# An encoder layer on one core: tokens laid out by the host with the depth on the rows, and the first three units opened side by side

## The chip, the cores and the metric

The kernel runs on one core of a Trainium2 chip. The metric is the device time of one execution in microseconds; lower is better. The host's work on the inputs before the launch is not part of it.

## What is computed

One layer of a streaming encoder (model width 1024) for 512 prompt tokens and 64 sample tokens, 576 in all, which share the weights. Cut to what matters here:

```python
def token_mixer(x, w_in, ...):
    (hq, hf, hi, hg, aq, ak, av, iq, ik, iw, g_hg, g_att) = split_in(einsum('btd,dc->btc', x, w_in))
    o_hg  = hgrn2(hq, hf, hi)                      # gated linear recurrence, chunks of 64
    o_att = dsa(aq, ak, av, iq, ik, iw)            # attention over keys that a light indexer (iq, ik, iw) chooses
    merged = sigmoid(g_hg) * (y_hg @ w_br_hg) + sigmoid(g_att) * (o_att @ w_br_att)
    return merged @ w_out
x = LN1(alpha * x + token_mixer(x));  x = LN2(alpha * x + hier_moe(x))   # 16 experts, two per token
```

All inputs are float32. The change touches the first columns of the product `x @ w_in` alone: those of `iq`, the indexer's queries (256 columns).

## The kernel before

The program is five instruction streams (SyncE for loads, TensorE, ScalarE, VectorE, GpSimd), ordered by semaphores written out by hand.

**Products in three passes.** A float32 operand is split into a high part (`fp32r`, a copy by ScalarE) and a low part (the value less the high part, by VectorE). A product is three matmuls into one PSUM bank: high x high, high x low, low x high. The tokens are held transposed, depth on the 128 rows: `x_hi` and `x_lo` are 128 x 8 x 576, eight depth tiles (KD = 8) of all 576 tokens.

**Groups and units.** The columns of `w_in` are worked off in groups of 256. SyncE loads group g into one of two slots of `w_raw` (`load_group`), ScalarE cuts its high part (`cut`, L1325), VectorE its low part (`low_part`, L1792). Each group serves several units: a unit is 128 columns for 288 tokens (half of them), 8 depth tiles x 3 passes = 24 matmuls of 288 columns (`chunk`, L868). Units go round three PSUM banks (BANKS = 3): unit n waits until unit n - 3 was evacuated, and ScalarE's `evacuate` (L1361) waits for the unit's last matmul and copies the bank to SBUF. Group 0 (`iq`) has units 0 to 3, group 1 (`ik`, 68 columns wide) units 4 and 5, then come the forget gates, and so on. The loop over units (`for n in range(NU)`) is TensorE's backbone up to the output projection: indexer scores, the recurrence's steps and the attention are inserted between its matmuls.

**The opening.** SyncE issues, in this order: the identity, three token tiles of 128 tokens (tokens on the rows), weight group 0, the fourth tile and the half tile of the sample, group 1, the indexer's cached keys twice, then four constants, the recurrence's state, and the groups that follow. TensorE transposes the tiles (`transpose_x`, L807), eight 128 x 128 transposes each, into PSUM; ScalarE copies them to `x_hi` (`x_high`, L1369), VectorE subtracts for `x_lo` (L1798). Units 0 and 1 are done by `first_unit` (L824), pass by pass, so that the first pass of unit 0 needs three token tiles only; unit 2 is the first of the ordinary form. On ScalarE the order is: five `x_high` with `cut(0)` in between, `cut(1)`, then

```python
act.wait_ge(s_const, 80)     # identity, reset, pairs, small, normw have landed (16 each)
```

and the loop with the evacuations. SyncE runs far ahead: it waits only before group 2 and 3, until the group two before was cut.

**Later stages.** Branch projections, output projection, layer norm, routing (with token tiles of the first layer norm transposed on the semaphore `s_tx`, which also counts the opening's five tiles), 16 experts, final layer norm.

Of the kernel before, what the change touches and what calls it, by code (L numbers as in the profile page):

```python
# [6 lines left out]
F32 = mybir.dt.float32  # L7
# [3 lines left out]
ALU = mybir.AluOpType  # L11
# [3 lines left out]
P = 128  # L15
D = 1024
# [156 lines left out]
def encoder_layer(nc, x_prompt, x_sample, cache_k, cache_v, cache_idx_k, state_hgrn, w_in, hg_norm_w,  # L173
# [24 lines left out]
    with ExitStack() as ctx:  # L198
# [85 lines left out]
        xtok_area = Area(mixer_end)  # L284
        xtok = xtok_area("xtok", [P, NT, D])
# [160 lines left out]
        turned_x = [ppf[0], ppf[1], pwf[0], pwf[1], ppf[1]]  # L446

# [4 lines left out]

        s_x = [sem(f"s_xin{i}") for i in range(NT)]
# [135 lines left out]
        for g, (kind, _, _) in enumerate(groups):  # L589
            landed[g % RAW] += 32 if kind == "branch" else 16  # L590
            raw_need.append(landed[g % RAW])
# [20 lines left out]
        def _(sp):  # L612
            xp = x_prompt[0].rearrange("(i p) d -> i p d", p=P)
# [32 lines left out]
            for g in range(2, NG):  # L646
                if units[opens[min(g, OUT0 - 1)]][1] == "br":
                    break
                load_group(g)
# [92 lines left out]
            sp.wait_ge(s_tx, 2 * NT)  # L742
# [55 lines left out]
        def _(pe):  # L798
            pe.wait_ge(s_const, 16)

            def transpose_x(i):
                pe.wait_ge(s_x[i], 16)
                if i == NT - 1:
                    pe.wait_ge(s_xl, 2)
                r = ROWS[i]
                for k in range(KD):
                    mm = pe.transpose(turned_x[i][:, k * P:k * P + r], xtok[0:r, i, k * P:(k + 1) * P], ident[0:r, 0:r])  # L807
                mm.then_inc(s_tx, 1)

            def first_unit(half):  # L810

                bank = pp[:, half, 0:HT]
                at, end = half * HT, (half + 1) * HT
                tiles = 3 if half == 0 else NT
                pe.wait_ge(s_wh, 1)
                pe.wait_ge(s_xh, tiles)
                pe.wait_ge(s_xl, 1)
                for y, (lw, rx) in enumerate(((wh, xh), (wh, xl), (wl, xh))):
                    if y == 1:
                        pe.wait_ge(s_xl, tiles)  # L820
                    if y == 2:
                        pe.wait_ge(s_wl, 1)
                    for k in range(KD):
                        mm = pe.matmul(bank, lw[:, 0, k, 0:P], rx[:, k, at:end], start=(y == 0 and k == 0), stop=(y == 2 and k == KD - 1))  # L824
                mm.then_inc(s_full[half], 1)
# [46 lines left out]
            def index_transposes():  # L872

                pe.wait_ge(s_kic, 32)
# [437 lines left out]
        def _(act):  # L1312
# [54 lines left out]
            def x_high(i):  # L1367
                act.wait_ge(s_tx, i + 1)
                act.activation(xh[:, :, i * P:i * P + ROWS[i]], turned_x[i].rearrange("p (k t) -> p k t", k=KD)[:, :, 0:ROWS[i]],  # L1369
                               ACT.Copy).then_inc(s_xh, 1)  # L1370
# [169 lines left out]
            for n in range(BR0):  # L1540
# [3 lines left out]
                if n == unit_of["hf", 0, 0]:  # L1544
                    act.wait_ge(s_xl, NT)
# [37 lines left out]
            def x1_copy(i):  # L1583
                act.wait_ge(s_tx, NT + i + 1)
# [197 lines left out]
        def _(dve):  # L1782
# [12 lines left out]
            for i in range(NT):  # L1795
                at, end = i * P, i * P + ROWS[i]
                dve.wait_ge(s_xh, i + 1)
                dve.tensor_tensor(xl[:, :, at:end], turned_x[i].rearrange("p (k t) -> p k t", k=KD)[:, :, 0:ROWS[i]],  # L1798
                                  xh[:, :, at:end].bitcast(F32), ALU.subtract).then_inc(s_xl, 1)
                if i == 3:  # L1800
                    low_part(0)
# [507 lines left out]
            def last_normal():  # L2309
# [3 lines left out]
                dve.wait_ge(s_tx, 2 * NT)  # L2313
# [115 lines left out]
            for i in range(NT):  # L2429
                r = ROWS[i]  # L2430
                dve.wait_ge(s_tx, 2 * NT + i + 1)
# [40 lines left out]
_INS = ("x_prompt", "x_sample", "cache_k", "cache_v", "cache_idx_k", "state_hgrn", "w_in", "hg_norm_w",  # L2472
# [25 lines left out]
```

## Time and profile before

| | us |
|---|---|
| median of 3 runs | 792.02 |
| lowest, highest | 791.45, 792.83 |
| span of the profiled execution (first to last instruction) | 789.8 |
| TensorE busy in it | 725.2 (92%) |
| mean granted TensorE clock | 0.966 |

The profiled execution is known by its span; no time of its own with what lies around the span is given, and the median of the runs is 2.2 us above it. In the views, times count from the span's start, L12 is line 12 of the kernel, PE is TensorE's matmul, PEld its weight load, DVE VectorE, ACT ScalarE, POOL GpSimd, SPq SyncE's queue. "x8" is a count of instructions merged into one row, and "<-" in brackets names what ended an engine's idle time. A matmul's row is as long as its way through the array, so that rows of successive matmuls overlap: how fast they go is read from their starts. PEclk is the granted clock: 1.00 is 2.4 GHz, 0.50 is 1.2 GHz.

### The profile page before, as it was taken

What the parts mean: (1) busy time and instruction counts of PE and PEld (TensorE: products, weight loads), DVE (VectorE), ACT (ScalarE), POOL (GpSimd) and SP (SyncE); (2) the same over time, 40 slices, a digit from 0 to 9 for tenths busy, and PEclk for the clock granted to TensorE, in tenths of its full rate; (3) what the DMA queues carried; (4) which work ended last, traced back from release to release, by engine and by line L of the source; (5) the groups of instructions that cost most, each with busy time, mean ns of one, the idle gap of its engine ahead of it and who ended that gap; (6) DMA issues with size and microseconds to landing.
All of it is one profiled execution on the core that took longest, in us unless ns stands there. A gap on an engine that the chain in (4) does not pass through costs nothing.

```text
span 789.8 us, 13435 instructions
## 1 busy us (share of the span) xinstructions
PE 725.2 (92%) x5291; PEld 640.8 (81%) x5291; DVE 563.0 (71%) x1048; ACT 394.7 (50%) x653; POOL 49.2 (6%) x39
## 2 busy tenths in 40 slices
PE   6999999999999899989999999999789999999940
PEld 6989999999999899977778989987677777777620
DVE  4144967788884999777753466474887998898647
ACT  4347762467525432255556532310327888888611
POOL 0000000000000000000000000000010111010465
PEclk8999999999999999999999999999979999999965
DMA  8332121121223324144020693660649999999883
GB/s 243 109 115 64 55 97 55 55 88 52 85 85 110 107 95 127 54 159 167 16 70 31 224 368 96 154 234 27 249 156 304 373 374 369 393 365 391 230 175 120
DMA packets 95233, 131.06 MB, mean 166 GB/s; under 512 B 10721, under 2 KB 77281, under 8 KB 95169
## 3 DMA queue, kind: packets, MB, share of 16 engines
q1 hardware_dynamic: 87712, 106.98, 40.5%
q0 software_dynamic: 3360, 12.06, 6.0%
q10 hardware_dynamic: 4096, 11.14, 3.6%
q8 instruction: 43, 0.70, 0.4%
q14 instruction: 22, 0.17, 0.1%
HBM read 111.13 MB, written 18.89 MB: 165 GB/s over the span
## 4 chain that ended last, share of the span: by engine, by line
PE 68%; DVE 14%; ACT 6%; DMA 5%; issue 4%; POOL 1%; SPq 1%; ACTq 0%; DVEq 0%; POOLq 0%
PE pp L868 27%; PE pw L1219 11%; PE pp L1066 5%; PE pp L1242 5%; PE pp L848 3%; PE pw L926 2%; ACT w_hi L1325 2%; DVE w_lo L1792 2%; PE pw L1035 2%; PE pw L1015 2%; PE pp L999 2%; PE pp L1205 1%; DMA Gt<-ye_d,deste 1%; DMA xtok<-in_x_sample_dram 1%; PE pp L824 1%
## 5 line engine op out<-in xcount | busy, mean ns | idle before, releaser
L868 PE MATMUL pp<-x_hi,w_hi 128*128 128x288 f32 (+1 forms) x608 | 187.6, 309 | 4.6 <-DVE w_lo L1792 3.2
L868 PE MATMUL pp<-x_lo,w_hi 128*128 128x288 f32 (+1 forms) x608 | 179.2, 295 | 0.0
L868 PE MATMUL pp<-x_hi,w_lo 128*128 128x288 f32 (+1 forms) x608 | 179.1, 295 | 0.0
L868 PEld LDWEIGHTS pp<-x_hi,w_hi 128*128 128x128 f32 (+1 forms) x608 | 114.6, 189 | 12.6 <-issue 9.6
L868 PEld LDWEIGHTS pp<-x_lo,w_hi 128*128 128x128 f32 (+1 forms) x608 | 113.6, 187 | 0.2
L868 PEld LDWEIGHTS pp<-x_hi,w_lo 128*128 128x128 f32 (+1 forms) x608 | 113.4, 186 | 0.0
L1792 DVE TENSOR_TENSOR w_lo<-w_raw,w_hi 128x2048 fp32r<-128x2048 f32 (+1 forms) x30 | 67.1, 2235 | 33.3 <-ACT w_hi L1325 33.1
L2285 DVE TENSOR_TENSOR glo<-wgu,ghi 128x1024 fp32r<-128x1024 f32 x64 | 76.7, 1219 | 1.7 <-ACT ghi L1602 1.5
L1602 ACT ACTIVATE ghi<-wgu 128x1024 fp32r<-128x1024 f32 x64 | 65.6, 1055 | 0.0
L1726 POOL DMA_INDIRECT xg<-x_d,stok x16 | 17.8, 1110 | 694.4 <-DVE stok L2335 578.3
L1325 ACT ACTIVATE w_hi<-w_raw 128x2048 fp32r<-128x2048 f32 (+1 forms) x30 | 56.0, 1865 | 5.0 <-ACT gring L1361 4.1
L1219 PE MATMUL pw<-ghi,xTh 128*112 128x512 f32 x128 | 52.2, 408 | 4.8 <-issue 4.6
L1219 PE MATMUL pw<-glo,xTh 128*112 128x512 f32 x128 | 50.9, 398 | 0.0
L1219 PE MATMUL pw<-ghi,xTl 128*112 128x512 f32 x128 | 50.8, 397 | 0.0
L848 PE MATMUL pp<-w_hi,x_hi 128*128 128x256 f32 (+1 forms) x160 | 45.2, 282 | 0.0
L848 PE MATMUL pp<-w_lo,x_hi 128*128 128x256 f32 (+1 forms) x160 | 45.1, 282 | 0.0
L848 PE MATMUL pp<-w_hi,x_lo 128*128 128x256 f32 (+1 forms) x160 | 45.1, 282 | 0.0
L2346 DVE TENSOR_TENSOR dlo<-wd,dhi 128x1024 fp32r<-128x1024 f32 x30 | 35.4, 1222 | 12.3 <-ACT dhi L1618 12.3
L868 PE MATMUL pp<-y_hi,w_hi 128*128 128x288 f32 x128 | 38.1, 298 | 2.3 <-DVE gring L2075 2.3
L868 PE MATMUL pp<-y_hi,w_lo 128*128 128x288 f32 x128 | 37.8, 295 | 0.0
L1914 DVE TENSOR_REDUCE AT<-Gm 64x64 f32<-64x448 f32 x36 | 34.4, 957 | 0.9
L1219 PEld LDWEIGHTS pw<-ghi,xTh 128*112 128x112 f32 x128 | 22.6, 177 | 14.0 <-issue 7.3
(359 smaller groups left out, 1620.9 us busy)
## 6 DMA issues: line engine op xcount, KB each, us to landing
w_raw<-in_w_in_dram SPq DMA_DIRECT2D x23, 1024.0 KB, 5.3
wgu<-in_w_gate_dram SPq DMA_DIRECT2D x16, 1024.0 KB, 12.5
wgu<-in_w_up_dram SPq DMA_DIRECT2D x16, 1024.0 KB, 14.7
wd<-in_w_down_dram SPq DMA_DIRECT2D x16, 1024.0 KB, 13.5
ye_d<-ysb ACTq DMA_DIRECT2D x14, 448.0 KB, 6.6
gates_d<-gring ACTq DMA_DIRECT2D x16, 288.0 KB, 2.1
w_raw<-in_w_out_dram SPq DMA_DIRECT2D x4, 1024.0 KB, 6.5
gates_early<-gates_d SPq DMA_DIRECT2D x4, 576.0 KB, 4.0
```

The lines of the kernel that those rows point to most:

```text
L848: mm = pe.matmul(pp[0:r, b, 0:GW], lx[:, k, part * P:part * P + r], rw[:, g % 2, k, :], start=(k == 0 and y == 0), stop=(k == last and y = ...
L868: mm = pe.matmul(pp[0:wide, b, 0:HT], lw, rx, start=(k == 0 and y == 0), stop=(k == last and y == 2))
L1066: mm = pe.matmul(pp[0:r, 2 * b + j // 2, GW * (j % 2):GW * (j % 2 + wide)], lx[:, k, i * P:i * P + r], w, start=(k == 0 and y == 0), stop= ...
L1219: mm = pe.matmul(pw[0:CAP, e % 2, :], lx[:, k, :], rw[:, k, :], start=(k == 0 and y == 0), stop=(k == KD - 1 and y == 2))
L1242: mm = pe.matmul(ppf[1][0:CAP, half * 512:(half + 1) * 512], lh[:, f, :], rw[:, half * 512:(half + 1) * 512], start=(f == 0 and y == 0), s ...
L1325: act.activation(w_hi(g)[:, :, 0:width], raw[:, g % RAW, :, 0:width], ACT.Copy).then_inc(s_wh, 1)
L1602: act.activation(ghi[e % 2][:, 2 * n:2 * n + 2, :], wgu[e % WS][:, 2 * n:2 * n + 2, :], ACT.Copy).then_inc(m_gh, 1)
L1726: pool.indirect_dma_start(xg[0:CAP, j, :], None, x1_d, bass.IndirectOffsetOnAxis(ap=stok[0:CAP, e:e + 1], axis=0)).then_inc(m_g[j], 16)
L1792: dve.tensor_tensor(w_lo(g)[:, :, 0:width], raw[:, g % RAW, :, 0:width], w_hi(g)[:, :, 0:width].bitcast(F32), ALU.subtract).then_inc(s_wl, 1)
L1914: ins = dve.tensor_reduce(AT[lo:lo + HALF, u % 2, lo:lo + HALF], Gm[lo:lo + HALF].rearrange("p l t -> p t l"), AX.X, ALU.add)
L2285: dve.tensor_tensor(glo[e % WS][:, 2 * n:2 * n + 2, :], wgu[e % WS][:, 2 * n:2 * n + 2, :], ghi[e % 2][:, 2 * n:2 * n + 2, :].bitcast(F32) ...
L2346: dve.tensor_tensor(dlo[e % WS][:, f, :], wd[e % WS][:, f, :], dhi(e)[f][:].bitcast(F32), ALU.subtract).then_inc(m_dl, 1)
```

## The change

The host hands over one more input, `c_start`: for each depth tile, on 128 rows, the 576 tokens' values of that depth (prompt, then sample) and beside them the 256 weights of group 0, 832 floats a row. SyncE loads it first, in five transfers of 1, 1, 2, 2 and 2 depth tiles, then groups 1 and 2, the identity, and the rest as before. There are no transposes of the input. Per depth tile ScalarE cuts the high part of the weights and of the tokens, VectorE the low parts; TensorE, after eight matmuls on a tile of ones, takes the depth tiles in order and does for each the three passes of units 0, 1 and 2, each in its own PSUM bank. The loop over units begins with unit 3. Counts on the semaphores follow.

```diff
-        xtok = xtok_area("xtok", [P, NT, D])
+        start = start_area("start", [P, KD, T + GW])
+        DEPTHS = [(0, 1), (1, 2), (2, 4), (4, 6), (6, 8)]
...
         def _(sp):
-            sp.dma_start(ident[:], c_ident).then_inc(s_const, 16)
-            for i in range(3):
-                sp.dma_start(xtok[:, i, :], xp[i]).then_inc(s_x[i], 16)
+            for n, (k, end) in enumerate(DEPTHS):
+                sp.dma_start(start[:, k:end, :], c_start[k:end].rearrange("k p c -> p k c")).then_inc(s_x[n], 16)
...
-                if g >= RAW:
+                if g > RAW:
...
-            load_group(0)
-            sp.dma_start(xtok[:, 3, :], xp[3]).then_inc(s_x[3], 16)
-            sp.dma_start(xtok[0:64, 4, :], x_sample[0]).then_inc(s_x[4], 16)
             load_group(1)
-
+            load_group(2)
+            sp.dma_start(ident[:], c_ident).then_inc(s_const, 16)
             for dup in range(2):
                 sp.dma_start(kic[:, :, dup, :], ...).then_inc(s_kic, 16)
             sp.dma_start(reset[:], c_reset).then_inc(s_const, 16)
...
         def _(pe):
-            def first_unit(half):
...
+            def opening():
+                for k in range(KD):
+                    last = k == KD - 1
+                    for y, (lw, rx) in enumerate(((wh, xh), (wh, xl), (wl, xh))):
+                        if y == 0:
+                            if last:
+                                pe.wait_ge(s_wh, 1)
+                            pe.wait_ge(s_xh, 2 * k + 1 if last else 2 * k + 2)
+                        elif y == 1:
+                            pe.wait_ge(s_xl, 2 * k + 1)
+                        elif last:
+                            pe.wait_ge(s_wl, 1)
+                        else:
+                            pe.wait_ge(s_xl, 2 * k + 2)
+                        for n in range(BANKS):
+                            _, _, c, part = units[n]
+                            mm = pe.matmul(pp[:, n, 0:HT], lw[:, 0, k, c * P:(c + 1) * P], rx[:, k, part * HT:(part + 1) * HT],
+                                           start=(y == 0 and k == 0), stop=(y == 2 and last))
+                            if last and y == 2:
+                                mm.then_inc(s_full[n], 1)
...
             def index_transposes():
+                pe.wait_ge(s_const, 80)
...
-            for i in range(NT):
-                transpose_x(i)
-            for n in range(NU):
-                if n < 2:
-                    first_unit(n)
-                    continue
+            pe.wait_ge(s_ones, 1)
+            for _ in range(8):
+                pe.matmul(pw[:, 0, 0:P], ones[:], ones[:], start=True, stop=True)
+            opening()
+            for n in range(BANKS, NU):
...
-            def x_high(i):
...
+            def start_high(k):
+                for n, (first, _) in enumerate(DEPTHS):
+                    if k == first:
+                        act.wait_ge(s_x[n], 16)
+                act.activation(wh[:, 0, k, :], start[:, k, T:T + GW], ACT.Copy).then_inc(s_wh if k == KD - 1 else s_xh, 1)
+                act.activation(xh[:, k, :], start[:, k, 0:T], ACT.Copy).then_inc(s_xh, 1)
...
-            for i in range(NT):
-                x_high(i)
-                if i == 1:
-                    cut(0)
+            for k in range(KD):
+                start_high(k)
             cut(1)
             act.wait_ge(s_const, 80)
...
+            for k in range(KD):                      # VectorE, in place of the five subtractions and low_part(0)
+                last = k == KD - 1
+                dve.wait_ge(s_xh, 2 * k + 1 if last else 2 * k + 2)
+                dve.tensor_tensor(xl[:, k, :], start[:, k, 0:T], xh[:, k, :].bitcast(F32), ALU.subtract).then_inc(s_xl, 1)
+                if last:
+                    dve.wait_ge(s_wh, 1)
+                dve.tensor_tensor(wl[:, 0, k, :], start[:, k, T:T + GW], wh[:, 0, k, :].bitcast(F32),
+                                  ALU.subtract).then_inc(s_wl if last else s_xl, 1)
             low_part(1)
...
+def opening_inputs(inputs):
+    x = np.concatenate([inputs["x_prompt"][0], inputs["x_sample"][0]], axis=0).T.reshape(KD, P, T)
+    w = inputs["w_in"][0][:, C_IQ:C_IQ + GW].reshape(KD, P, GW)
+    return {"c_start": np.concatenate([x, w], axis=2)}
```

## Rows read from the trace of the kernel before

**Rows 1.** The page's chain that ended last, by engine

```profile
PE 68%; DVE 14%; ACT 6%; DMA 5%; issue 4%; POOL 1%; SPq 1%; ACTq 0%; DVEq 0%; POOLq 0%
```

**Rows 2.** The same chain in order of time, 0 to 60: start, us, what

```profile
3.89 9.36 DMA xtok<-in_x_sample_dram
13.30 1.11 PE pp L807 x8
...
39.41 0.22 PE pw L876 x2
```

**Rows 3.** Windows by stage: length, engines' busy time (instructions), clock, DMA share, GB/s

```profile
26.50:260.00 233.50, 231.98 (x2101) 220.26 (x2099) 161.97 (x267) 126.93 (x242) 0.00 (x0) 1.00 0.24 73
260.00:440.00 180.00, 172.29 (x1377) 152.39 (x1376) 132.04 (x341) 83.69 (x195) 0.00 (x0) 1.00 0.28 92
```

**Rows 4.** Timeline of TensorE: start, us, line, operation, tiles, shapes, count

```profile
4.96 3.65 PE L807 MATMUL pp<-ident,xtok 128*128 128x128 f32 x16 [4.96 <-DMA xtok<-in_x_prompt_dram]
...
11.88 1.10 PE L807 MATMUL pw<-ident,xtok 128*128 128x128 f32 x8 [1.75 <-DMA xtok<-in_x_prompt_dram]
...
14.34 2.29 PE L824 MATMUL pp<-x_hi,w_hi 128*128 128x288 f32 x8
...
20.17 1.23 PE L824 MATMUL pp<-x_hi,w_hi 128*128 128x288 f32 x8
...
23.36 0.29 PE L868 MATMUL pp<-x_hi,w_hi 128*128 128x288 f32 x1
...
26.52 0.30 PE L868 MATMUL pp<-x_hi,w_hi 128*128 128x288 f32 x1
```

**Rows 5.** Windows around changes of the granted clock (third number from the end)

```profile
10.10:11.90 1.80, 0.04 (x2) 0.03 (x1) 0.83 (x1) 1.53 (x1) 0.00 (x0) 1.00 1.07 343
...
14.30:20.00 5.70, 5.70 (x25) 5.66 (x24) 4.71 (x5) 1.14 (x2) 0.00 (x0) 0.50 0.57 151
20.00:26.50 6.50, 6.50 (x50) 6.50 (x50) 0.00 (x0) 0.82 (x2) 0.00 (x0) 1.00 0.90 296
...
597.00:600.20 3.20, 3.12 (x8) 2.29 (x9) 3.20 (x4) 3.20 (x4) 0.00 (x0) 0.50 1.08 385
```

**Rows 6.** Timeline of ScalarE, VectorE and SyncE's queue

```profile
10.37 1.91 ACT L1325 ACTIVATE w_hi<-w_raw 128x2048 fp32r<-128x2048 f32 x1 [0.70 <-DMA w_raw<-in_w_in_dram]
10.71 1.94 SPq L641 DMA_DIRECT2D normw<-in_hg_norm_w_dram  x1
...
14.94 0.65 ACT L1325 ACTIVATE w_hi<-w_raw 128x544 fp32r<-128x544 f32 x1
15.49 2.28 DVE L1792 TENSOR_TENSOR w_lo<-w_raw,w_hi 128x2048 fp32r<-128x2048 f32 x1
...
18.29 0.72 DVE L1792 TENSOR_TENSOR w_lo<-w_raw,w_hi 128x544 fp32r<-128x544 f32 x1
...
20.43 0.41 ACT L1361 ACTIVATE qi<-pp 128x288 f32<-128x288 f32 x1 [4.84 <-PE pp L824]
...
30.23 1.91 ACT L1325 ACTIVATE w_hi<-w_raw 128x2048 fp32r<-128x2048 f32 x1
```

**Rows 7.** DMA issues in 0 to 40: count, KB each, us to landing

```profile
ident<-in_c_ident_dram SPq DMA_DIRECT2D x1, 64.0 KB, 1.9
...
normw<-in_hg_norm_w_dram SPq DMA_DIRECT2D x1, 0.5 KB, 5.8
```

**Rows 8.** Windows of the opening, as rows 3 (the last number is GB/s)

```profile
0.00:2.00 2.00, 0.00 (x0) 0.00 (x0) 0.00 (x0) 1.24 (x1) 0.71 (x7) 1.00 0.09 17
...
4.00:5.00 1.00, 0.04 (x1) 0.07 (x2) 0.00 (x0) 0.00 (x0) 0.00 (x0) 1.00 1.04 418
...
11.00:12.00 1.00, 0.12 (x1) 0.13 (x2) 0.00 (x0) 1.00 (x1) 0.00 (x0) 1.00 1.09 249
12.00:13.00 1.00, 0.97 (x8) 0.73 (x8) 0.00 (x0) 1.00 (x2) 0.00 (x0) 1.00 1.34 152
13.00:14.00 1.00, 0.70 (x7) 0.70 (x7) 0.78 (x1) 1.00 (x2) 0.00 (x0) 0.60 1.38 247
```

More of the change, by code:

```diff
@@ L170, with encoder_layer @@
 LEVEL_PARTS = [(0, 1), (2, 3, 4), (5, 6)]
-def encoder_layer(nc, x_prompt, x_sample, cache_k, cache_v, cache_idx_k, state_hgrn, w_in, hg_norm_w,
+def encoder_layer(nc, x_prompt, x_sample, c_start, cache_k, cache_v, cache_idx_k, state_hgrn, w_in, hg_norm_w,
                   w_br_hg, w_br_att, w_out, ln1_g, ln1_b, ln2_g, ln2_b, w_rg, b_rg, w_re, b_re,
@@ L283, in encoder_layer @@
         assert ia.at <= sbuf_end
-        xtok_area = Area(mixer_end)
-        xtok = xtok_area("xtok", [P, NT, D])
+        start_area = Area(mixer_end)
+        start = start_area("start", [P, KD, T + GW])
         aa = Area(mixer_end)
@@ L589, in encoder_layer @@
         for g, (kind, _, _) in enumerate(groups):
-            landed[g % RAW] += 32 if kind == "branch" else 16
+            landed[g % RAW] += 0 if g == 0 else 32 if kind == "branch" else 16
             raw_need.append(landed[g % RAW])
@@ L648, in _ @@
                     break
-                load_group(g)
+                if g > 2:
+                    load_group(g)
                 if g == 3:
@@ L741, in _ @@
             sp.wait_ge(s_x1d, 16 * (NT + 1))
-            sp.wait_ge(s_tx, 2 * NT)
+            sp.wait_ge(s_tx, NT)
             sp.wait_ge(m_g[0], 16)
@@ L798, in _ @@
         def _(pe):
[L799 to L805, printed above, removed]
-                for k in range(KD):
-                    mm = pe.transpose(turned_x[i][:, k * P:k * P + r], xtok[0:r, i, k * P:(k + 1) * P], ident[0:r, 0:r])
-                mm.then_inc(s_tx, 1)
-            def first_unit(half):
[L812 to L825, printed above, removed]
+            def opening():
+                for k in range(KD):
+                    last = k == KD - 1
[16 more added lines that the diff above has]
+                                mm.then_inc(s_full[n], 1)
             def chunk(n, k):
@@ L1544, in _ @@
                 if n == unit_of["hf", 0, 0]:
-                    act.wait_ge(s_xl, NT)
+                    act.wait_ge(s_xl, 2 * KD - 1)
+                    act.wait_ge(s_wl, 1)
                 evacuate(n)
@@ L1583, in x1_copy @@
             def x1_copy(i):
-                act.wait_ge(s_tx, NT + i + 1)
+                act.wait_ge(s_tx, i + 1)
                 if i >= 2:
@@ L1793, in low_part @@
                                   w_hi(g)[:, :, 0:width].bitcast(F32), ALU.subtract).then_inc(s_wl, 1)
[L1795 to L1801, printed above, removed]
+            for k in range(KD):
[6 more added lines that the diff above has]
+                                  ALU.subtract).then_inc(s_wl if last else s_xl, 1)
             low_part(1)
@@ L2312, in last_normal @@
                 x = xr[0:64, i, :]
-                dve.wait_ge(s_tx, 2 * NT)
+                dve.wait_ge(s_tx, NT)
                 link(dve.scalar_tensor_tensor(x, x, mv[0:64, i, 0:1], lnr[0:64, 0, :], ALU.subtract, ALU.mult))
@@ L2430, in _ @@
                 r = ROWS[i]
-                dve.wait_ge(s_tx, 2 * NT + i + 1)
+                dve.wait_ge(s_tx, NT + i + 1)
                 dve.wait_ge(s_yg[i], 32)
@@ L2469, in constants @@
             "c_tidf": np.repeat((t[:, None] + P * np.arange(NT)[None, :]).astype(np.float32)[:, :, None], NX, axis=2)}
[L2472 removed]
+def opening_inputs(inputs):
+    import numpy as np
+    x = np.concatenate([inputs["x_prompt"][0], inputs["x_sample"][0]], axis=0).T.reshape(KD, P, T)
+    w = inputs["w_in"][0][:, C_IQ:C_IQ + GW].reshape(KD, P, GW)
+    return {"c_start": np.concatenate([x, w], axis=2)}
+_INS = ("x_prompt", "x_sample", "c_start", "cache_k", "cache_v", "cache_idx_k", "state_hgrn", "w_in", "hg_norm_w",
         "w_br_hg", "w_br_att", "w_out", "ln1_g", "ln1_b", "ln2_g", "ln2_b", "w_rg", "b_rg", "w_re", "b_re",
@@ L2486 @@
     nc = _bacc.Bacc("TRN2", target_bir_lowering=False, num_devices=1)
+    inputs = {name: _np.asarray(a) for name, a in inputs.items()}
+    inputs.update(opening_inputs(inputs))
     source = {name: _np.ascontiguousarray(inputs[name]) for name in _INS}
```

5 lines of the change are left out of this document (removed).

## The prediction, made before the changed kernel ran

> **What bounds the kernel now.** I read the page first: the chain that ended last is 68% TensorE [rows 1]. Then the chain in order of time, for its beginning: it hangs on the landing of the last token tile (to 13.25) and goes through that tile's transposes at 13.30 [rows 2], and from there TensorE follows on TensorE. Third, what TensorE does later: in 26.5 to 260 it is busy 231.98 of 233.50 us, in 260 to 440 172.29 of 180 [rows 3]. So whatever moves the start of the dense matmuls moves all that follows, and the question is one of the first 26.52 us: that is when the fourth unit (unit 3, the first that the change leaves in its old form) starts [rows 4]. Everything below asks when it will start.
>
> Rows 4 also give the matmul's two prices: 24 matmuls of 288 columns from 14.34 to 20.17 (0.243 us each), the next 24 from 20.17 to 23.36 (0.133 us each). Rows 5 have the reason: the granted clock is 0.50 in 14.3 to 20.0 and 1.00 after. It fell after TensorE had stood nearly idle from 10.1 to 11.9 (0.04 us busy). The column says 1.00 before that too [rows 8], but the first 16 transposes took 3.65 us (0.23 each) and the eight at 11.88 took 1.10 (0.137 each) [rows 4], so I read the beginning as the low level (1.2 GHz), left somewhere between 5 and 11.9.
>
> **What goes.** 40 transposes, five wide ScalarE copies and five VectorE subtractions that followed them, and the two units that ran one after the other. All lie before 26.52; they are not subtracted one by one, since the new opening replaces them whole.
>
> **When the depth tiles arrive.** Five transfers bring 8 x 128 rows of 832 floats, 3,328 KB: exactly the bytes of the tokens (2,304) and of weight group 0 (1,024) before. The first is 416 KB, where the identity and the first token tile were 576 KB and released TensorE at 4.96 [rows 4]; 160 KB less at 0.4 MB per us (418 GB/s in a full stretch [rows 8]) is about 4.5. Before, the identity, three token tiles and the group, 2,624 KB, had landed when ScalarE cut it at 10.37 [rows 6]; another 704 KB at 390 GB/s is 1.85 us, so the last pair lands near 12.2, the pair before it near 10.0.
>
> **What ScalarE and VectorE add.** Per depth tile ScalarE copies 256 and 576 elements. From 2,048 in 1.91 us and 544 in 0.65 [rows 6], a line through both gives 0.41 and 0.68, 1.09 a tile. VectorE (2,048 in 2.28, 544 in 0.72) takes 0.75 and 0.42, 1.17 a tile. Both are hidden behind the transfers until the last pair: ScalarE 12.2 to 14.4, VectorE's last low part by 15.6, three matmuls, end at about 16.3. That is the opening's earliest end.
>
> **What TensorE adds.** 72 matmuls, nine a tile: 9.6 us at the high level, 17.5 at the low one. It can start when tile 0 is cut, 4.5 + 1.09 = 5.6. The eight matmuls on ones stand ahead: they wait only for GpSimd's memset inside the first 2 us [rows 8], and cost between 1.1 us (eight at 0.137) and 3.7 (counted twice, at 0.23), so they are over by 5.7 at the latest and cost nothing; I give them no early rise of the clock either, since a pause follows them. In the low level TensorE is slower than its data and so stays busy; before, the first rise came between the start of the transposes at 4.96 and 11.88, the second by 20.0 with steady work from 13.30 on [rows 2, 4, 5]. I put it between these, at 10.6: 21 matmuls done, 51 x 0.133 = 6.8 us left, end at 17.5. Ends for the range: 16.3 (data alone) and 5.6 + 17.5 = 23.1 (low throughout).
>
> **What is late next.** Unit 3 needs PSUM bank 0, which ScalarE's evacuation of unit 0 frees. Ahead of it on ScalarE stands, as before, the wait for all five constants (80 counts), and this wait has no cover now. Before, the fifth constant (normw) was issued at 10.71 and landed 5.8 later, at 16.5 [rows 6, 7], while the first evacuation was due only at 20.43 [rows 6]: 3.9 us of slack. SP's queue now has weight group 2 in front of the identity, both index-key copies and the constants: 1,024 KB more ahead of normw, the rest of the bytes being the same. At 390 GB/s that is 2.7 us: normw at 19.2. Ends: 17.9, if the slow stretch from 11 to 14 (249, 152 and 247 GB/s [rows 8], 1.3 us more than at 390) were not met again; 23.4, if group 2 moved at 152. I take 19.2, since its rows are like those of group 0. Behind that wait on ScalarE are the three evacuations of all banks, and TensorE's unit 3 waits for the first: 19.2 + 0.41 [rows 6] + 0.1 of signalling = 19.7. So the constants, and not the opening, set the start of unit 3, and TensorE is idle from 17.5 to 19.7.
>
> That idle time is as long as the one after which the level fell before (1.8 us). A fall costs the difference of the levels while it lasts: the stretch from 597 is 3.2 us at 0.50 [rows 5], about 1.6 lost, and the one up to 20.0 cost unit 0 24 x 0.110 = 2.6. I take 1.7, with 0 (no fall) and 3.3 (6.7 us low) as ends.
>
> The other moves cost nothing. Group 2 was cut at 30.23 [rows 6], 3.7 us after unit 3's start, and lands before the constants; SP's loads of the state and of group 3 stand behind normw and slip by the same 2.7 us, less than unit 3 comes forward by, and group 3 is needed two units later still; group 1's cut (0.65) and low part (0.72) [rows 6] run in the gap ahead of 19.2. The identity is first used at 39.41 [rows 2], 12.9 us after unit 3's start. The smaller counts on the transposes' semaphore are the same waits.
>
> **One rule against it.** The Trainium skill (DMA: Bandwidth & Descriptors, Rules for kernel authors) wants at least 1 MiB in a DMA for full bandwidth, and warns that smaller ones pay overhead; none of the five opening transfers is that large. The trace disagrees for 512 KB: between 4.96 and 10.37 two token tiles and the group, 2.1 MB, landed at 388 GB/s. What such an overhead would do here is rival 4, worked out from rows.
>
> **Sum.** 26.52 - 19.7 = 6.8 earlier, less 1.7 for the clock: 5.1. The profiled span of 789.8 becomes 784.7. The median of the runs, 792.02, is 2.2 above the span, so 786.9.
>
> **Rivals.**
> 1. The clock holds over the gap: 6.8, 785.2. For it: in 260 to 440 TensorE idles 7.7 us in all and the clock stays at 1.00 [rows 3]. Against: the fall after 10.1 to 11.9.
> 2. The constants land before the opening ends. Then the opening decides: with its end at 17.5 unit 3 starts at 18.0, a gain of 8.5, 783.5; at its earliest end 16.8, 9.7, 782.3; with a level that rises 1.5 us later some 784.3. For it: the low end of 17.9. Against: the added megabyte is in the queue in any case.
> 3. TensorE stays at the low level to the end of the opening: 23.1 + 0.5 = 23.6, 2.9 gained, less up to 1.7 in unit 3: 789.1 to 790.8. It needs pauses that keep the level down; but at 2.19 us a tile against 1.17 for the data there are none after tile 0.
> 4. Slower: each transfer is charged its fixed part one after the other. The identity, 64 KB, took 1.9 us to land [rows 7], of which 0.17 are bytes: 1.7. Fourteen transfers, up to normw, in series would be 24 us on top of 5,333 KB at 390 (14.0): constants at 38.6, unit 3 at 39, 12.6 later than now, 804.6. It turns slower from 0.5 us of unhidden charge a transfer (7 us in 14). Against: the 388 GB/s above.
> 5. The gain is given back later, to within 1.6 us. TensorE's idle time up to 260, 1.5 us, speaks against it; another low stretch like that from 597 would take 1.6.
>
> **Chances.** The forecast (constants decide, the clock falls) 0.45; rival 1 0.27; rival 2 0.12; rival 3 0.07; rival 4 0.04; rival 5 0.05. A change under 0.2% (1.6 us; the runs shown spread over 1.4) can't be told from none. Faster: the forecast, rivals 1 and 2 and half of rival 3, 0.88. Same: the rest of rival 3 and most of rival 5, 0.07. Slower: 0.05. The range runs from 783.0 (rival 2, nearly whole) to 789.5 (the forecast with the longer low stretch and a constant 0.9 later).
>
> **What would show it.** Right: first matmul of the opening near 5.6; its last near 17.5; ScalarE idle before the first evacuation, ended by a DMA and not by TensorE; unit 3 near 19.7; a granted clock of 0.50 just after. Wrong: an evacuation that follows the opening's last matmul at once (rival 2), 0.24 us matmuls up to 23 (rival 3), depth tiles landing 2 us apart or more beyond their bytes (rival 4), new waits of TensorE after 26 (rival 5).

## The result, and the profile after

The changed kernel takes 790.82 us (median of 10 runs, 787.15 to 792.53), the kernel before in the same comparison 793.11 (10 runs, 791.45 to 794.88): ratio 0.9962, 95% interval 0.9948 to 0.9977, some 3.0 us (1.8 to 4.1) faster. Forecast were 786.9 us in all, within 783.0 to 789.5, and a gain of 5.1. The gain is there, but smaller, and the time lies above the range.

The profiled execution has a span of 790.7 and a time of 792.53: the slowest of the ten, while the profile of before (789.8) shows, as the experiments found, one of the quickest of its kernel. Read for the end, the two spans mislead; read by stage, they show where the lead went. First the page's chain by engine [rows 1], where DMA has gone from 5% to 7%:

```profile
PE 64%; DVE 15%; DMA 7%; ACT 6%; issue 4%; SPq 2%; POOL 1%; ACTq 0%; DVEq 0%; POOLq 0%
```

**The opening.** The chain in order of time, from 14.71 on, answers to [rows 2] (start, us, what):

```profile
14.71 4.19 DMA normw<-in_hg_norm_w_dram
...
18.93 0.42 ACT qi L1352
...
19.39 14.49 PE pp L859 x96
33.88 0.22 PE pw L868 x2
```

The chain no longer begins with a token tile but with the constants: normw landed at 18.90 and released ScalarE's first evacuation, which released unit 3. It was issued 4.0 us later than before (14.71 against 10.71 [rows 6]) and took 4.2 us to land instead of 5.8, so that it came 2.4 us later in all. TensorE's timeline and ScalarE's row [rows 4, 6]:

```profile
5.49 1.09 PE L813 MATMUL pp<-x_hi,w_hi 128*128 128x288 f32 x3 [0.69 <-ACT x_hi L1363]
...
7.89 0.92 PE L813 MATMUL pp<-x_hi,w_hi 128*128 128x288 f32 x3
...
11.12 0.56 PE L813 MATMUL pp<-x_hi,w_hi 128*128 128x288 f32 x3
...
12.31 0.56 PE L813 MATMUL pp<-x_hi,w_hi 128*128 128x288 f32 x3
...
16.68 0.55 PE L813 MATMUL pp<-x_hi,w_lo 128*128 128x288 f32 x3
...
18.93 1.02 ACT L1352 ACTIVATE qi<-pp 128x288 f32<-128x288 f32 x3 [4.12 <-DMA normw<-in_hg_norm_w_dram]
...
19.39 0.40 PE L859 MATMUL pp<-x_hi,w_hi 128*128 128x288 f32 x1 [2.16 <-ACT qi L1352]
```

The first depth tile took 2.40 us (nine matmuls at 0.267, the last three of them at 0.24), those from 11.12 on 1.19 (0.132 each): the low level at first, the high one then. The bracket at 18.93 is the one to read: ScalarE had waited 4.12 us, and a DMA ended it. TensorE stood for 2.16. And the clock after it [rows 5]:

```profile
17.00:20.00 3.00, 0.84 (x6) 0.61 (x5) 0.00 (x0) 1.02 (x3) 0.00 (x0) 0.99 0.62 149
20.00:23.40 3.40, 3.40 (x16) 3.40 (x15) 0.00 (x0) 0.00 (x0) 0.00 (x0) 0.51 0.92 300
23.40:26.50 3.10, 3.10 (x26) 3.10 (x25) 0.00 (x0) 2.10 (x2) 0.00 (x0) 1.00 0.00 0
```

Unit 3 began 7.1 us earlier than before (26.52 to 19.39), unit 4 5.5 earlier (29.72 to 24.20), the difference being the low stretch from 20.0.

**After it.** The windows up to 440 [rows 3] look as before:

```profile
26.50:260.00 233.50, 230.95 (x2091) 219.06 (x2090) 167.32 (x278) 128.27 (x245) 0.00 (x0) 1.00 0.26 81
260.00:440.00 180.00, 173.41 (x1375) 153.32 (x1374) 130.37 (x334) 80.75 (x190) 0.00 (x0) 0.99 0.27 88
```

The lead shrinks where the chain is no longer TensorE's. Here it is from the end of the attention to the output projection, in the kernel before:

```profile
441.04 7.25 DMA gates_late<-gates_d
...
497.24 5.54 DMA w_raw<-in_w_out_dram
502.81 1.93 ACT wo_hi L1325
504.76 2.30 DVE wo_lo L1792
507.20 14.26 PE pp L1066 x96
```

and in the changed kernel:

```profile
436.82 8.08 DMA gates_late<-gates_d
...
493.85 7.01 DMA w_raw<-in_w_out_dram
500.89 1.92 ACT wo_hi L1316
502.83 2.30 DVE wo_lo L1784
505.27 14.27 PE pp L1058 x96
```

The lead (old start less new start of the same row) is 4.2 us at the load of the gates, 3.4 at the issue of the last load of w_out (the output projection's weights) and 1.9 at the output projection: the load of 1,024 KB took 7.01 us instead of 5.54. TensorE's waits for what is cut from it, before and after:

```profile
PE pp L1066 <- DVE wo_lo L1792: 1.0, 1, 1.0
```

```profile
PE pp L1058 <- DVE wo_lo L1784: 2.4, 1, 2.4
```

Then this execution lost more near the end of the experts: ScalarE waited 4.1 us for the up weights of one of them (chain, 560 to 792), and the clock fell for 6.8 us behind it (windows):

```profile
698.59 20.33 DMA wgu<-in_w_up_dram
718.94 1.07 ACT ghi L1594
```

```profile
723.10:729.90 6.80, 5.03 (x13) 3.61 (x13) 6.80 (x8) 5.96 (x7) 0.00 (x0) 0.50 1.03 399
```

### The profile page after: what moved, and what is told of

The parts are those of the page before. It is cut to its first block, busy times and chain, and to the rows that moved or that the text cites. A ratio compares the mean times of both kernels' runs of the same rounds, so it can differ in the third digit from the quotient of the medians.

```text
span 790.7 us, 13403 instructions
## 1 busy us (share of the span) xinstructions
PE 725.1 (92%) x5267; PEld 639.6 (81%) x5267; DVE 564.0 (71%) x1058; ACT 395.4 (50%) x663; POOL 48.8 (6%) x39
## 4 chain that ended last, share of the span: by engine, by line
PE 64%; DVE 15%; DMA 7%; ACT 6%; issue 4%; SPq 2%; POOL 1%; ACTq 0%; DVEq 0%; POOLq 0%
PE pp L859 27%; PE pw L1210 10%; PE pp L1058 5%; PE pp L1233 4%; PE pp L839 3%; DMA wgu<-in_w_up_dram 3%; PE pw L918 2%; ACT w_hi L1316 2%; DVE w_lo L1784 2%; PE pw L1027 2%; PE pw L1007 2%; PE pp L991 2%; PE pp L1196 1%; DMA Gt<-ye_d,deste 1%; DVE stats L2099 1%
## 5 line engine op out<-in xcount | busy, mean ns | idle before, releaser
L1784 DVE TENSOR_TENSOR w_lo<-w_raw,w_hi 128x2048 fp32r<-128x2048 f32 (+1 forms) x29 | 64.8, 2234 | 30.5 <-ACT w_hi L1316 30.3
L1718 POOL DMA_INDIRECT xg<-x_d,stok x16 | 17.5, 1094 | 690.9 <-DVE stok L2328 576.4
L1316 ACT ACTIVATE w_hi<-w_raw 128x2048 fp32r<-128x2048 f32 (+1 forms) x29 | 54.0, 1863 | 4.5 <-ACT gring L1352 4.4
```

The costliest lines, as they stand in the source:

```text
L1316: act.activation(w_hi(g)[:, :, 0:width], raw[:, g % RAW, :, 0:width], ACT.Copy).then_inc(s_wh, 1)
L1718: pool.indirect_dma_start(xg[0:CAP, j, :], None, x1_d, bass.IndirectOffsetOnAxis(ap=stok[0:CAP, e:e + 1], axis=0)).then_inc(m_g[j], 16)
L1784: dve.tensor_tensor(w_lo(g)[:, :, 0:width], raw[:, g % RAW, :, 0:width], w_hi(g)[:, :, 0:width].bitcast(F32), ALU.subtract).then_inc(s_wl, 1)
```

## The experiments

Four theories. **A**: the expert weights' stream paces the end, and a lead on TensorE runs into it. **B**: the lead is lost to transfers between attention and experts. **C**: the clock falls at places that differ from execution to execution, and the profile of before was a quick one. **D**, formed after the repeats: a fetch of TensorE's program runs through the same DMA engines as the last load of w_out, and the change has moved it into that load. Beside them, the parts of the forecast: do the constants set unit 3's start, and do the ones-matmuls matter?

### The constants and the gap

**e1_const_first**: groups 1 and 2 behind the constants.

```diff
-            load_group(1)
-            load_group(2)
             sp.dma_start(ident[:], c_ident).then_inc(s_const, 16)
...
             sp.dma_start(normw[:], ...).then_inc(s_const, 16)
+            load_group(1)
+            load_group(2)
```

> The changed kernel with the index keys and the five constants issued ahead of weight groups 1 and 2. Every theory: normw lands near 15.5 and no longer sets the first evacuation; unit 3 starts near 17.8 without a fall of the clock, about 8.7 us before its time in the old kernel (5.5 at the same place in the changed kernel once the fall is paid). What becomes of the 3 us more: theory A (the expert weights' transfers pace the end of the expert stage, and their stream begins only when routing is done, so it moves with the lead): they reach the end nearly whole, 785 to 786 where the old kernel has 793, ratio 0.990 to 0.992. Theory B (the lead is lost on the way, before the experts, to transfers and clock falls that don't move with it): less than half arrives, 0.994 to 0.996.

**e2_fill_gap**: ten more matmuls on ones behind the opening, so that TensorE's pause is shorter.

```diff
             opening()
+            for _ in range(10):
+                pe.matmul(pw[:, 0, 0:P], ones[:], ones[:], start=True, stop=True)
```

> The changed kernel with ten more matmuls on ones behind the opening, so that TensorE works while the constants are awaited. Unit 3 starts at 19.4 as in the changed kernel, but the clock should stay at 1.00, so that the lead at unit 4 is 7 and not 5.5. Theory A: the 1.6 us more reach the end, ratio about 0.994 against the changed kernel's 0.9962. Theory B: no more than 0.5 us arrives, 0.9956 to 0.997.

Measured: e1 0.9943 (0.9924 to 0.9961; 789.2 us), e2 0.9948 (0.993 to 0.9966; 789.71). The row of the first evacuation, in e1 and then in e2:

```profile
18.98 1.02 ACT L1352 ACTIVATE qi<-pp 128x288 f32<-128x288 f32 x3 [2.18 <-PE pp L813]
```

```profile
19.31 1.02 ACT L1354 ACTIVATE qi<-pp 128x288 f32<-128x288 f32 x3 [4.16 <-DMA normw<-in_hg_norm_w_dram]
```

In e1 normw landed at 15.35 and the evacuation waits for the opening's matmuls: the constants had been the bound. That it came no earlier is the clock, which fell at 10.9 in the opening (the last matmul at 18.85 instead of 16.94). In e2 the pause was filled and no fall followed; but without the filling there was none either in four of the nine executions counted below, so that one profile does not show that the filling kept the clock up. Against the changed kernel's first interval (0.9948 to 0.9977) e1 lies just below it and e2 on its edge; both lie inside that of the same kernel timed again (e12, 0.9939 to 0.9972). A gain in the opening of up to 2 us hardly shows at the end: e1 falls into B's range, e2 between the two. The edit of e2 also moved the fetch that theory D is about, which its expectation did not reckon with.

### Theory A: less for the experts' queues to do

**e3_after_light** and **e4_before_light** store a quarter of the columns of each expert's output. The rest of that buffer is filled from another input by seven loads of 896 KB behind weight groups 4 to 10, so the layer's outputs are not the right ones. Cut to the store:

```diff
...
-                act.dma_start(ye_v[e], ysb[0:CAP, e % 2, :]).then_inc(m_ys[e % 2], 16)
+                act.dma_start(ye_v[e][:, 0:D // 4], ysb[0:CAP, e % 2, 0:D // 4]).then_inc(m_ys[e % 2], 16)
```

> The changed kernel, but each expert's rows are stored with a quarter of their columns (the rest of that buffer is filled from another input early in the kernel, a mebibyte at a time behind seven weight groups; the outputs are not the reference's). That takes about a twelfth from the traffic of the expert stage, in which the weights' stream needs 11.0 us an expert and TensorE 9.6. Theory A: the margin of the weights no longer reaches zero, the expert stage is TensorE's, and the distance to the old kernel with the same edit (next run) grows from 3.0 to 4 to 5.5 us. Theory B: the distance stays at 2.5 to 3.5.

> The old kernel with the edit of the run above. Its last weights had a margin of 0.3 us left, so theories A and B both expect it within 2 us of the old kernel; what is read is its distance to the run above, 4 to 5.5 us by A and 2.5 to 3.5 by B, and how much margin the last expert's weights have.

Measured: 0.993 (0.9904 to 0.9955) and 0.9975 (0.9958 to 0.9992): each kernel is some 2 us faster with the lighter stream, and between the light kernels lie 3.6 us instead of 3.0. TensorE's waits in 690 to 760, in e3 and in e4, name no expert weight:

```profile
PE pp L1236 <- DVE hTl L2359: 1.6, 1, 1.6
```

```profile
PE pp L1245 <- DVE hTl L2366: 1.6, 1, 1.6
```

The times alone do not decide: 3.6 lies between B's range (2.5 to 3.5) and A's (4 to 5.5), and the two intervals leave it open by some 2 us either way. What speaks against A is the stage itself. From the first gather of tokens to the end it takes 212.9 us in the one profile after, 208.8, 209.5 and 210.7 in three other executions of the changed kernel, and 210.1 to 210.4 in three of the kernel before: the same but for the late weights of the one profile. So A explains that profile's end and not the lead that is missing on average.

### Theory C: the same kernels again

**e5_before_b**, **e7_before_c** (the kernel before), **e6_after_b**, **e8_after_c** (the changed one), and later, timed, **e12_after_timed** and **e16_after2** (the changed one): no edit.

> The old kernel again, for a second look at where its time goes. Theory C (the profile of the old kernel that the prediction used was an early one: the places where the clock falls change from execution to execution, and it met no fall between 20 and 570): this one falls at one or two of the places where TensorE pauses (about 270, 334, 449, 506) and each costs 1 to 3 us; its span is 791 to 793. Theory B (the new kernel loses part of its lead to transfers that don't move with it): the stretches between the index transposes at 39 and the last gate load at 581 to 584 take as long as in the first profile, within 0.5 us.

> The changed kernel again. Theory C: opening as in its first profile within 0.5 us but for the clock (unit 4 between 5 and 7 us ahead of the old kernel's), and the rest as long as in the old kernel but for the falls of the clock that each execution happens to have. Theory B: again some 3 us lost between 39 and 582 against the old kernel's profiles, in the same places (the gate loads near 445, the last load of the output weights near 500).

> The old kernel a third time. Theory C: its opening too varies, by up to 3 us, with the fall of the clock near 13 (6.8 us low in two profiles); where it lasts 3.4 us, unit 3 starts about 1.7 us earlier than 26.5. Theory B: unit 3 at 26.3 to 26.7 again.

> The changed kernel a third time, read as the run before last. Theory C: the sum of its stretches from 39 to 582 differs from the old kernel's profiles by no more than those differ among themselves. Theory B: it stays 2 to 3 us longer.

> The changed kernel, timed beside the three runs above: ratio 0.995 to 0.998 as the first time, the fetch inside the load at 495 to 496, the load 6.3 to 7.0 us.

Worked out from the profiles (starts of units 3 and 4, us from issue to landing of the last load of w_out, and the starts of low stretches of the clock before 520):

| | span | unit 3 | unit 4 | load | clock falls (us low, 3.4 if not said) |
|---|---|---|---|---|---|
| before | 789.8 | 26.52 | 29.72 | 5.54 | 13.2 (6.8) |
| e5 | 792.2 | 27.18 | 30.38 | 5.46 | 12.3 (6.8), 278.5 |
| e7 | 794.1 | 28.33 | 31.52 | 5.50 | 14.3 (6.8), 342.0 |
| after | 790.7 | 19.39 | 24.20 | 7.01 | 19.9, 334.0 |
| e6 | 787.3 | 20.40 | 23.70 | 6.71 | 10.8, 270.2, 335.1 |
| e8 | 788.3 | 20.46 | 23.77 | 7.07 | 334.0, 504.6 |
| e12 | 787.1 | 18.93 | 22.23 | 7.52 | 270.0 |

C holds for the spread: spans of the kernel before differ by 4.3 us, and the one shown was the quickest. Not all of that is the clock: the old opening has the same 6.8 us of low clock in all three, and unit 3 starts at 26.52 to 28.33. The falls' price can be read from one pair of rows, the same 96 matmuls of the output projection in e16 and in e15 (below), with a fall at 505.4 and with none:

```profile
505.91 15.65 PE pp L1058 x96
```

```profile
504.61 14.26 PE pp L1058 x96
```

Means of the three old and the four new rows: unit 4 starts 7.1 us earlier, the span is 3.7 shorter, so 3.4 are lost on the way. By stretch, new less old: from the index keys' transposes to the first product of the attention (near 341) +0.55; attention +0.3; from it to the last load of the gates +0.35; **from there to the landing of w_out +1.6 (54.4 to 54.5 us before, 55.7 to 56.5 after)**; to the experts' first gather +0.4; to the end +0.25. Only the fourth is larger than its spread within a kernel. That is where B points, and C does not explain it.

### Theory D: the fetch in the load

The queue that the page calls "q8 instruction" made 43 fetches of 16 KB in each of the two kernels (page: packets, MB, share):

```profile
q8 instruction: 43, 0.70, 0.4%
```

Here is the stretch of the last load of w_out in the changed kernel (queue: packets, MB, share of 16 engines; issue: KB, us to landing):

```profile
q1 hardware_dynamic: 3101, 1.06, 61.1%
q8 instruction: 1, 0.02, 1.2%
issues: line engine op xcount, KB each, median us to landing
w_raw<-in_w_out_dram SPq DMA_DIRECT2D x1, 1024.0 KB, 7.0
```

One fetch began 1.84 us after the issue and took 1.38 us (1.2% of 16 engines' 7.1 us). In the kernel before it had begun 2.2 us ahead of the issue. The fetch stands at nearly the same time in both (495.1 and 495.7); it is the load that came 3.4 us earlier. Forty waits that are met at once, which the trace shows as 20 instructions of two waits each, move TensorE's program against its fetches:

**e9_after_waits**, again as **e15_after_waits2**; **e10_const_waits** has them and e1's order.

```diff
-            pe.wait_ge(s_ones, 1)
+            for _ in range(40):
+                pe.wait_ge(s_ones, 1)
```

> The changed kernel with 40 waits more at the head of TensorE's program, all on a semaphore that is long met, while it has nothing else to do. They move by 40 instructions what each later 16 KB fetch of TensorE's program coincides with. Theory D (in the changed kernel one such fetch falls into the last load of the output weights, whose part on one DMA engine then waits for it; in the old kernel it falls ahead of that load): the fetch moves to about 492, before the load begins at 495; the load lands 5.1 to 5.6 us after its issue and not 6.3 to 7.0; TensorE waits 1.0 us for it and not 2.4, and its clock doesn't fall at 505; 1.5 to 2.5 us are gained on the changed kernel. Rival (the slow landing belongs to the order of the loads): the load takes 6.3 to 7.0 us again and the time is the changed kernel's.

> Constants ahead of groups 1 and 2, and the 40 waits. Theory D: both gains add up: 1.5 us for the earlier unit 3 and 1.5 to 2.5 for the fetch, ratio 0.990 to 0.992. Rival: as the run with the constants first alone, 0.994.

> The new kernel with 40 met waits, timed again beside the next. Theory D: 0.7 to 2.5 us less than the next run, load 5.1 to 5.6 us. Rival: the same time.

> The new kernel, timed beside the run above: ratio 0.995 to 0.997, load 6.3 to 7.1 us.

The stretch of that load in e9 (now without a fetch; e15's is the same, 5.5):

```profile
q1 hardware_dynamic: 3123, 1.06, 76.3%
...
w_raw<-in_w_out_dram SPq DMA_DIRECT2D x1, 1024.0 KB, 5.5
```

and in e16, the changed kernel in the same comparison as e15:

```profile
q1 hardware_dynamic: 3094, 1.06, 55.8%
q8 instruction: 1, 0.02, 1.3%
...
w_raw<-in_w_out_dram SPq DMA_DIRECT2D x1, 1024.0 KB, 7.4
```

| | load | fetch after issue | ratio (interval) |
|---|---|---|---|
| e9, with waits | 5.52 | -2.14 | 0.9943 (0.9929 to 0.9957) |
| e12, without | 7.52 | +2.26 | 0.9955 (0.9939 to 0.9972) |
| e15, with waits | 5.52 | -1.88 | 0.9952 (0.9933 to 0.997) |
| e16, without | 7.41 | +2.07 | 0.9961 (0.9947 to 0.9974) |

The fetch left the load, and the load took 5.5 us again: D's local part is shown, and so is that the fetch is of TensorE's program, since instructions added there moved it. All 20 profiles divide in the same way. From the last load of the gates to the landing of w_out it is 55.7 to 56.5 us in the eight with the fetch in the load, and 54.4 to 54.6 in the twelve without, among them e2, whose extra matmuls had moved the fetch to 2.0 us ahead of the issue (load 5.51). From there to the experts' first gather it is 76.9 us in sixteen of them, and 78.3 to 79.6 in the four in which the clock fell near 505, all four behind a long load. So in every profile the delay lasts to the experts' first gather.

At the end of the kernel the two pairs give 0.9 and 0.7 us, both of the expected sign, but each pair's intervals overlap. The start can hide a part of it: in the profiles of e9 and e15 unit 3 comes 3.2 and 4.0 us after the opening's last matmul (1.1 to 2.6 in the changed kernel's five), both have the fall of the clock there, and unit 4 starts at 24.7 and 24.8, against 22.2 to 24.2. Whether the waits bring this about, two profiles do not tell. How much of the 1.6 us reaches the end is not settled.

e10 was the fastest kernel, beating both, and inside D's range (0.990 to 0.992): 0.9905 (0.9889 to 0.9921), 786.18 us (6 runs, 782.65 to 786.8). From e1 it differs by the waits alone, and that distance is 3.0 us (the intervals just do not touch), more than the fetch costs in the load; the profile of e1 has falls of the clock at 10.9 and 270.3 as well. In e10's profile, the fastest of the six runs, the clock did not fall before 563.8, and unit 3 began at 17.21, right behind the opening:

```profile
16.75 1.02 ACT L1353 ACTIVATE qi<-pp 128x288 f32<-128x288 f32 x3 [0.61 <-PE pp L813]
17.21 0.40 PE L859 MATMUL pp<-x_hi,w_hi 128*128 128x288 f32 x1 [0.30 <-ACT qi L1353]
```

**The reverse**, in the kernel before: met waits to bring the fetch into the load (**e13_before_w185**: 75 and 110; **e17_before_w215**, **e18_before_w230**: 75 and 140, 75 and 155), and a control (**e14_before_w40**: 40 and none).

```diff
             for i in range(NT):
+                for _ in range({0: 75, 3: 110}.get(i, 0)):
+                    pe.wait_ge(s_ones, 1)
                 transpose_x(i)
```

> The old kernel with 185 met waits at TensorE's start (75 ahead of the first tile's transposes, 110 ahead of the fourth's), which bring the next fetch, 17.6 us later in the old kernel, forward into the last load of the output weights. Theory D: a fetch begins 0.5 to 3 us after the load's first packet, the load takes 6.3 to 7.1 us from issue to landing and not 5.5, and the stretch from the last gate load to this landing 56 us and not 54.5. Rival (the order of loads in the new kernel makes it): 5.5 and 54.5. The waits themselves may put unit 3 off by up to 2 us, so the end time is not read.

> The old kernel with 40 met waits at TensorE's start, hidden behind the first tile's transfer: the fetch moves from 3 to some 6 us ahead of the load. Both theories: load 5.1 to 5.6 us, time as the old kernel within 0.15%. It is the control: waits alone change nothing.

> The kernel before with 215 waits added on TensorE that are met when it comes to them (75 ahead of its first transposes, 140 ahead of those of the fourth token tile); nothing else is changed, and its start comes some 2 us later for them. In the run with 185 waits the fetch of TensorE's program came 5.7 us after the issue of the last load of w_out, just after that load had landed, and the load took 5.51 us; 30 waits more should bring the fetch forward to some 2 to 3 us after the issue, into the load. Theory D (the fetch delays the load): the load takes 6.7 to 7.5 us, and from the last gate load to its landing it is 55.6 to 56.4 us, in a kernel with the old opening. Rival (it is something of the new opening, its lead or its clock): the load takes 5.5 to 5.7 us wherever the fetch falls, and the stretch stays at 54.4 to 54.5. If the fetch stays outside the load, nothing is told.

> As the run with 215 waits, with 230 (75 and 155): the fetch should start some 0 to 1.5 us after the load's issue. Theory D: 6.7 to 7.5 us if it starts after the issue, 5.5 to 5.7 if before it. Rival: 5.5 to 5.7 in either case.

Measured: e13 1.0007 (0.9994 to 1.0019), e14 1.0 (0.9985 to 1.0014); e17 and e18 single runs of 794.45 and 796.86 beside 795.14. The fetch did not go where it was wanted: it began 5.7, 5.3 and 5.1 us after the issue with 185, 215 and 230 waits, at the landing, and the load took 5.51, 5.46 and 5.47; in the control it began 1.6 ahead of the issue, and the load took 5.69. The trace has the 185, 215 and 230 waits as 92, 107 and 115 instructions, half of what the expectations reckon with. So the reverse stayed inconclusive for this load; it shows only that added waits and a moved fetch, by themselves, lengthen nothing.

But the kernel before has the same meeting at other loads. One in e17, of w_in, issued at 307.1, with a fetch 2.5 us later:

```profile
q1 hardware_dynamic: 1319, 1.32, 62.6%
q8 instruction: 1, 0.02, 0.9%
...
w_raw<-in_w_in_dram SPq DMA_DIRECT2D x1, 1024.0 KB, 6.6
```

and the same load in the profile of before, without one:

```profile
q1 hardware_dynamic: 1317, 1.32, 74.0%
...
w_raw<-in_w_in_dram SPq DMA_DIRECT2D x1, 1024.0 KB, 5.5
```

Over all 20 profiles, loads of 1,024 KB of w_in and w_out with less than 40 KB of others beside them from their first packet to their landing: some 130 met no fetch, in the microsecond ahead of their issue neither, and took 4.92 to 5.69 us. Twenty, the disputed ones among them, met a fetch that began 1 to 3 us after their issue, and took 5.73 to 7.52; three of these are of the old opening (6.38, 6.49, 6.58). Where the fetch began after 4 us, 34 of 37 took 5.05 to 5.49 and three 6.46 to 6.79. Where it began within a microsecond of the issue, ahead of it or after, some 40 loads took anything from 4.97 to 7.08. So it is the meeting, and not the new opening, that lengthens a load.

### The ones-matmuls

**e11_no_warm**: without the eight.

```diff
-            pe.wait_ge(s_ones, 1)
-            for _ in range(8):
-                pe.matmul(pw[:, 0, 0:P], ones[:], ones[:], start=True, stop=True)
             opening()
```

> The changed kernel without its eight matmuls on ones. As the prediction has it they are hidden and give the clock nothing: the opening starts at 5.5 as before, its first 20 matmuls at 0.24 us, end near 17. If they do raise the clock early in some executions, the opening here is low up to 9 to 12.5 every time. TensorE's program is 32 instructions shorter, so by theory D the fetch falls some 3 us later, at 498 to 499: still inside the last load of the output weights or at its end, which lands 5.5 to 7 us after its issue.

Measured: 0.9946 (0.9931 to 0.9962), beside 0.9955 (0.9939 to 0.9972) with them. The high level came at 11.1 instead of 9.8, the opening's last matmul began at 17.49 instead of 16.94, and the constants hid it:

```profile
19.68 0.41 PE L859 MATMUL pp<-x_hi,w_hi 128*128 128x288 f32 x1 [1.90 <-ACT qi L1349]
```

The eight matmuls are worth nothing that the time shows. The clock may feel them: with them, in the changed kernel's five executions, matmuls follow each other at 0.13 us from 6.5 (e6) at the earliest and from 10.6 (e16) at the latest; without them, in the one profile that there is, from 11.3.

## Why the prediction was wrong

The time missed the range by 1.3 us. By the medians, the forecast of 786.9 lies 3.9 under the measured 790.82: 1.1 because the kernel before takes 793.11 over ten runs and not 792.02, and 2.8 because the gain is 2.3 by the medians (3.0 by the ratio) and not 5.1.

**The opening: right in the profiled execution, nearly term by term.** First matmul at 5.49 (forecast 5.6), last at 16.94 (17.5; the high level came at 9.8, not 10.6), normw at 18.90 (19.2), evacuation ended by a DMA, unit 3 at 19.39 (19.7), a low stretch right after, and a lead of 5.5 us behind it against the forecast 5.1. Rival 2 is out: e1 shows that the constants were the bound, and they landed after the opening's end in all five executions of the changed kernel (18.45 to 19.97). Rival 3 is out too, as the high level came by 10.6 in each.

Some of the closeness is luck. The prediction gave the matmuls on ones no early rise of the clock, and TensorE no pause after the first depth tile. In e6 the high level was there by 6.5, TensorE outran its data and waited 2.10 us for the third depth tile, the clock fell at 10.8, and the last matmul began at 19.26. Unit 3 hardly felt it (20.40), since the constants landed at 19.92.

**The fall of the clock: one of several ways.** Rival 1 had the clock hold. Of nine executions that had the gap behind the opening (the changed kernel's five, e3, e9, e11, e15), three show a fall in it, two had one at 10.8 to 10.9 in the opening, and four none. That the first profile shows the forecast's way is chance. Over four executions of the new kernel and three of the old unit 4's lead is 7.1 us, 2.0 more than forecast: 1.1 because the mean cost of the clock was less than the term of 1.7, and 0.8 because the old unit 4 starts at 30.5 on average and not at 29.7, as in the one profile that the prediction used.

**Rival 4: refuted.** The depth tiles landed at 4.42, 5.40, 8.23, 10.26 and 12.36; 12.2 was forecast for the last. From the first landing to the last that is 2,912 KB in 7.94 us, 375 GB/s (316 to 413 over the twelve profiles with the new opening), and no fixed part is charged in series. The rule of the Trainium skill that was weighed against the change (DMA: Bandwidth & Descriptors, Rules for kernel authors) asks for at least 1 MiB a DMA for the most bandwidth. A loss of the size that rival 4 needed, 0.5 us a transfer, does not show in these landings.

**The step that failed: "whatever moves the start of the dense matmuls moves all that follows".** It rested on TensorE's busy shares in 26.5 to 260 and 260 to 440 [rows 3], and rival 5, the gain given back, was held down to 0.05 with the same rows. But the kernel does not end there. From 437 on the chain of before goes through transfers, the load of the gates and the last of w_out (above), and the prediction draws on none of these rows. There 1.2 to 2.0 us are lost in every profile of the changed kernel, to a meeting that no count of removed work shows: with fewer instructions ahead of this point and the load 3.4 us earlier, a fetch of TensorE's program fell into the load instead of ahead of it. Of the 7.1 us at unit 4, 3.4 are lost by the end: 1.6 here, and some 1.8 in small parts, whose cause is open in the main; falls of the clock at 270 (8 of 12 profiles with the new opening) and at 505 (4 of 12, all with the long load) are among them, against two of eight at 277 to 279 and none at 505 with the old one. Whether the change makes these falls commoner is open. Rival 5, the gain given back, thus came in part: its price was the whole gain, and 3.0 us were left.

**The base.** The span of 789.8 was compared with a median of three runs and the difference taken as what lies around it. In every execution but one that has both, the time is 1.8 to 2.0 us above its span; the three runs were not enough to fix the base, whose spans went from 789.8 to 794.1.

The Trainium skill (Runtime: NRT & Kernel Launch, Instruction fetch mechanics) says that an engine's program is fetched in blocks of 16 KiB, 256 instructions, over a DMA queue that the engine's sequencer drives, and that the cost of crossing a block is mostly hidden. The trace agrees on the block: 43 packets, 0.70 MB, for some 10,900 instructions of TensorE. It does not agree that the cost is hidden, since a load that TensorE waits for took 6.7 to 7.5 us with a fetch in it and 5.5 without.

## What to carry to other kernels

A lead won at the start is worth what is left of it at the last place where a transfer, not the engine, sets the pace: follow the chain to the end of the kernel before calling the rest rigid. When a change removes or adds instructions on a busy engine, look at what its program fetches now meet. A few met waits can move them off a critical load (7.4 to 7.5 us became 5.5 here); what is left of that at the end has to be timed. Before a gain under 1% is forecast or explained, profile both kernels several times: one profile each gave spans with the wrong sign here.

## What the runs showed of the hardware

- **Fetches delay loads.** With a fetch of 16 KB begun 1 to 3 us into it, a lone load of 1,024 KB took 5.73 to 7.52 us instead of 4.92 to 5.69. The fetch took 0.96 us ahead of that load in the profile of before, and 1.38 and 1.61 inside it in the changed kernel's first and last profile; but ahead of it in e9 it took 1.35 as well. That the load waits for the one DMA engine that the fetch holds is argued, not shown.
- **The clock falls at short pauses, not at each, and not always the same.** After 2.2 us of pause it fell in some executions and held in others; a low stretch of 3.4 us cost 1.4 us on the same 96 matmuls. Spans of the kernel before differed by 4.3 us of 790 in three profiles, and falls are a part of that.
